# Norms, slot-row loads, bulk fills and VectorE preparation moved to other places in a two-layer transformer kernel

### What is the reference?

```python
mx = split(silu(c) @ w_mod[l] + b_mod[l], 6)          # mc likewise, from c_ctx
hx = rmsnorm(zx, norm1_g[l]) * (1 + mx[1]) + mx[0]    # hc likewise
q, i, ff, fb, g, dq, dkv, ga, gb = split_in(h @ w_in[l])
# gated linear attention, 4 heads, forward (ff) and backward (fb):
#   logf = log(lb + (1 - lb) * sigmoid(f)); k = 1 - f; chunked scan with exp(cumsum(logf))
a = readout(o_fwd + o_bwd, g)
m = softmax attention, 8 heads, low-rank q and kv, rotary keys (latent attends to context and latent)
z = z + mx[2] * ((sigmoid(ga) * (a @ w_pa) + sigmoid(gb) * (m @ w_pb)) @ w_o)
h = rmsnorm(z, norm2_g[l]) * (1 + mx[4]) + mx[3]
# router: 16 experts in 4 groups, best group, its best 2 experts, weights normalised
z = z + mx[5] * sum_of_2(w * ((silu(h @ w_gate[e]) * (h @ w_up[e])) @ w_down[e]))
```

### What was edited?

- Layer 0: the squares, their sum, the root and the product of Z with it come ahead of the first modulation products on ScalarE, TensorE and VectorE; VectorE then does the modulation itself. The first norm factor has a place of its own (`RS1`), and the gate weights' products wait for their rest by chunk of 1024.
- Constants not needed at first are loaded behind the first four modulation units, and the masks come as bytes.
- The fills of the slot buffers go out behind the units q, g and dkv of layer 0, two at each, where they all stood behind gb0.
- Preparation of the level steps (1 - f, logarithm, running sums) comes for direction 0 ahead of the rotary keys, for direction 1 among the steps of direction 0, for which K and the decay factors have a buffer for each direction.
- Second norm: squares and their sum among the output projections; VectorE modulates the last two tiles; two chunks of expert 0's up weights are split early in layer 0. The ranks of the router are done in fewer products.
- Experts: the slot rows are loaded by ScalarE's queue, one expert earlier; down weights are read as `(p k) n` in place of `(k p) n`.
- The end of a layer: four units of the next layer are loaded around the last two stores, ff of the next layer is rounded before the picks are weighed, `z_ready` counts tiles, and the sum of squares follows tile by tile.

```diff
+            for dst, src in ((rope, "k_rope"), (masks, "k_masks"), (before_m, "k_before"), (slot_no, "k_slot"), (pair, "k_pair")):
+                sp.dma_start(dst[tuple(slice(None) for _ in dst.shape)], a[src]).then_inc(S("later_consts"), 16)
+            sp.dma_start(wr[:], a["w_router"].rearrange("(k p) n -> p k n", p=P)).then_inc(S("later_consts"), 16)
...
-                    if units[n - 1][0] == ("gb0", 0):
-                        sp.wait_ge(*at("consts", "g", N_CONSTS))
-                        for rows, r in ((slots_in, 0), *((slots_out, r) for r in range(1, ROUNDS_OF_SLOTS))):
+                    place = FILL_BEHIND.index(units[n - 1][0]) if units[n - 1][0] in FILL_BEHIND else None
+                    if place is not None:
+                        sp.wait_ge(*at("later_consts", "g", N_LATER))
+                        fills = [(slots_in, 0), *((slots_out, r) for r in range(1, ROUNDS_OF_SLOTS))]
+                        for rows, r in fills[2 * place:2 * place + 2]:
                             sp.dma_start(rows.rearrange("(e r p) d -> r p e d", r=ROUNDS_OF_SLOTS, p=CAP)[r],
                                          rope[0:CAP, :, :].rearrange("p s t -> p (s t)").unsqueeze(1).to_broadcast([CAP, NE, D])) \
...
+                previous = ["gate", "up", "down", "gate"]
+                for first_units in (2, 0) if l + 1 < DEPTH else ():
+                    for _ in range(2):
+                        load(n, l + 1, nb)
+                        n += 1
+                    if first_units:
+                        store(last, 0)
+                if l + 1 == DEPTH:
+                    store(last, 0)
                 store(last, 1, "y_all_stored")
-                previous = ["gate", "up", "down", "gate"]
-            sp.wait_ge(*at("fin_rows", "g", 4))
...
+            sum_squares(("ssq1", 0), 0, "sq1", slice(0, T))
+            for i, unit in enumerate(MODS_EARLY):
+                for k in range(KD):
+                    mod_product(unit, k)
+                if i:
+                    mod_turn(MODS_EARLY[i - 1])
+            mod_turn(MODS_EARLY[-1])
...
-                pe.wait_ge(*at("unit_lo", l, CHUNKS))
                 for k in range(KD):
+                    pe.wait_ge(*at("unit_lo", l, k // 2 + 1))
...
+                def sum_square(k):
+                    if k == 0:
+                        claim(("ssq2", l))
+                    pe.wait_ge(*at("sq2", l, k + 1))
+                    x = mm(banks[:, bank["ssq2", l], some], ones[:, :], SQ[:, k % 2, some], start=(k == 0), stop=(k == KD - 1))
+                    if k < KD - 1:
+                        x.then_inc(S("sq2_used", l), 1)
+                    else:
+                        full(x, ("ssq2", l))
...
                         late_project(("y", l, m), "o1", slice((m - 4) * P, (m - 3) * P), some, H_late_hi, mix_lo)
+                        for k in ((0, 1), (2, 3), (4,), (5, 6))[m - 4]:
+                            sum_square(k)
...
+            act.wait_ge(*at("eps", "g", 1))
+            for k in range(KD):
+                act.wait_ge(*at("z_loaded", "g", k + 1))
+                if k >= 2:
+                    act.wait_ge(*at("sq1_used", 0, k - 1))
+                fn(SQ[:, k % 2, :], Z[:, k, :], ACT.Square).then_inc(S("sq1", 0), 1)
+            rsqrt(RS1, ("ssq1", 0), 0, "rs1", D, slice(0, T))
...
+                    if k == 3:
+                        for c in range(UP_EARLY[l]):
+                            act.wait_ge(*at("up_in0", l, 16))
+                            fn(w_hi["up"][:, c * 1024:(c + 1) * 1024], w_raw["up"][0][:, c * 1024:(c + 1) * 1024], ACT.Copy) \
+                                .then_inc(S("w_hi", l), 1)
...
+                def load_slots(j, p):
+                    act.dma_start(xs_tok[0:CAP, :], slots_in[rows_of(j, p), :]).then_inc(S("slots_landed", l), 16)
...
+                if l + 1 < DEPTH:
+                    act.wait_ge(*at("down_used", l, nb * NE))
+                    round_unit("ff", l + 1)
...
+            dve.wait_ge(*at("rs1", 0, 2))
+            for k in range(KD):
+                vv.tensor_tensor(H[:, k, :], Z[:, k, :], RS1, ALU.mult).then_inc(S("h1_n", 0), 1)
...
+                lag = 3 if l else 2
+                for k in range(KD + lag):
+                    if l and k < KD:
+                        vv.tensor_tensor(H[:, k, :], Z[:, k, :], RS1, ALU.mult).then_inc(S("h1_n", l), 1)
+                    elif k < KD:
+                        dve.wait_ge(*at("h1_n", 0, k + 1))
+                        for v in range(2):
+                            s = slice(v * NCTX, (v + 1) * NCTX)
+                            vv.tensor_scalar(H[:, k, s], H[:, k, s], gainA[:, 0, 0, k, v:v + 1], modT[:, 0, k, v:v + 1],
+                                             ALU.mult, ALU.add).then_inc(S("h1", 0), 1)
+                    if k >= lag:
...
+                def take_gates(d, h):
+                    vv.tensor_scalar(K[d][:, h, :], F[d][:, h, :], -1.0, 1.0, ALU.mult, ALU.add).then_inc(S("k_gate", l), 1)
+                def sum_gates(d, h):
+                    dve.wait_ge(*at("logf", l, d * HEADS + h + 1))
+                    for c in range(TILES):
+                        b = F[d][:, h, c * P:(c + 1) * P]
+                        b = b if d == 0 else b[:, ::-1]
+                        x = vv.tensor_tensor_scan(b, ones[:, :], b, 0.0, ALU.mult, ALU.add)
+                    x.then_inc(S("b_ready", l), 1)
+                for h in range(HEADS):
+                    take_gates(0, h)
+                dve.wait_ge(*at("h_back", l, KD))
+                vv.memset(att[0][:, :, :], 0.0).then_inc(S("att_zero", l), 1)
+                for h in range(HEADS):
+                    sum_gates(0, h)
...
-                    for h in range(HEADS):
-                        act.wait_ge(*at("k_gate", l, d * HEADS + h + 1))
-                        fn(F[d][:, h, :], F[d][:, h, :], ACT.Ln).then_inc(S("logf", l), 1)
                     for n, (m, h) in enumerate(STEPS):
                         act.wait_ge(*at("exponent", l, d * len(STEPS) + n + 1))
-                        v = Ex[:, n % 4, some].rearrange("p (b s m) -> p b s m", s=2, m=m)
+                        v = Ex[d][n % 3][:, some].rearrange("p (b s m) -> p b s m", s=2, m=m)
                         qs = 1 - d
                         fn(v[:, :, 1 - qs, :], v[:, :, 1 - qs, :], ACT.Exp, scale=-1.0)
                         fn(v[:, :, qs, :], v[:, :, qs, :], ACT.Exp).then_inc(S("decay", l), 1)
...
+                        if d == 0:
+                            if i == 4:
+                                vv.memset(att[1][:, :, :], 0.0).then_inc(S("att_zero", l), 1)
+                            if i in KEYS_AT:
+                                take_gates(1, KEYS_AT[i])
+                            if i in SUMS_AT:
+                                sum_gates(1, SUMS_AT[i])
...
+                for k in range(BY_DVE, KD):
+                    dve.wait_ge(*at("h2_n", l, k + 1))
+                    for v in halves:
+                        s = slice(v * NCTX, (v + 1) * NCTX)
+                        vv.tensor_scalar(H[:, k, s], H[:, k, s], gainA[:, l, 1, k, v:v + 1], modT[:, l, 24 + k, v:v + 1],
+                                         ALU.mult, ALU.add).then_inc(S("h2_n", l), 1)
...
+                def into_z(i):
+                    v = halves[i]
                     dve.wait_ge(*at("y_turned", l, i + 1))
                     s = slice(v * NCTX, (v + 1) * NCTX)
                     for k in range(KD):
-                        vv.scalar_tensor_tensor(out=Z[:, k, s], in0=banks[:, 4 * i + k // 2, k % 2 * NCTX:(k % 2 + 1) * NCTX],
-                                                scalar=modT[:, l, 40 + k, v:v + 1], in1=Z[:, k, s], op0=ALU.mult, op1=ALU.add)
-                vv.tensor_copy(small[:, 6, 0:1], small[:, 4, 0:1]).then_inc(S("z_ready", l), 1)
...
+                sum_rows(0)
+                sum_rows(1)
+                if n > 2:
+                    sum_rows(2)
+                    into_z(0)
+                    sum_rows(3)
+                into_z(len(halves) - 1)
```

More of the change, by code:

```diff
@@ L57 @@
 OUT_AT = {2 + i: i for i in range(4)}
+KEYS_AT = {6 + 4 * h: h for h in range(HEADS)}
+LOG_AT = {7 + 4 * h: h for h in range(HEADS)}
+SUMS_AT = {9 + 4 * h: h for h in range(HEADS)}
 MODS = [(l, j) for l in range(DEPTH) for j in range(12)]
@@ L381, in bass_hybrid_transformer @@
                [OL_r[:, k * T:(k + 1) * T] for k in range(2)]
-        unit_hi = [arena_r[:, 3 * 2048:5 * 2048], OL_r[:, 2 * T:10 * T]]
+        unit_hi = [[arena_r[:, i * 2048 + c * 1024:i * 2048 + (c + 1) * 1024] for i in (1, 3) for c in range(2)],
+                   [OL_r[:, 2 * T + c * 1024:2 * T + (c + 1) * 1024] for c in range(CHUNKS)]]
         H_late_hi = [VG_r[:, (4 + k) * T:(5 + k) * T] for k in range(4)] + [OL_r[:, (4 + k) * T:(5 + k) * T] for k in range(4)]
@@ L520, in store, with behind @@
                     sp.dma_start(slots_out[rows_of(j, p), :], yd[0:CAP, :]).then_inc(S(signal, l), 16)
```

(72 more changed lines are left out.)

164 lines of the change are left out of this document (77 added, 87 removed).

### What did one profiled run look like?

The page is one execution under the profiler, slowest core; times in us unless marked ns, Lnnn a source line. Parts: engine busy times, 40 slices in busy tenths (PEclk is TensorE's granted clock), DMA queues, the critical chain, the costliest instruction groups (busy, mean ns, idle before and its releaser), DMA issues.

```text
span 1950.1 us, 21942 instructions
## 1 busy us (share of the span) xinstructions
PE 1663.4 (85%) x7884; PEld 1177.0 (60%) x7884; DVE 1077.1 (55%) x1811; ACT 857.2 (44%) x1378; POOL 157.3 (8%) x126
## 2 busy tenths in 40 slices
PE   4899797888996993899999489886899949999993
PEld 2686465635664672677776278455578836776662
DVE  2211398737512324799997221379351148999982
ACT  2621153425401215677876352144240046777762
POOL 0440000002000002000000334000100010000000
PEclk8899998989998996999999699998899979999996
DMA  9312064428892423899995713171312547999972
GB/s 358 115 57 86 0 217 149 141 96 267 268 293 83 172 102 126 302 383 389 403 390 223 266 44 100 43 260 45 130 44 87 214 178 296 370 371 384 365 269 73
DMA packets 104788, 397.88 MB, mean 204 GB/s; under 512 B 5452, under 2 KB 10246, under 8 KB 96390
## 3 DMA queue, kind: packets, MB, share of 16 engines
q1 hardware_dynamic: 101254, 384.24, 54.4%
q0 software_dynamic: 3456, 12.58, 1.7%
HBM read 339.14 MB, written 57.67 MB: 203 GB/s over the span
## 4 chain that ended last, share of the span: by engine, by line
PE 70%; DMA 12%; DVE 11%; ACT 3%; issue 2%; POOL 1%; SPq 1%; POOLq 0%; DVEq 0%; ACTq 0%
PE banks L672 13%; PE banks L664 13%; DMA arena<-slots_in 7%; PE banks L988 5%; PE banks L989 5%; PE banks L990 5%; PE banks L790 3%; PE banks L650 3%; PE banks L1017 2%; PE banks L1018 2%; PE banks L1019 2%; PE banks L615 2%; DMA W<-in_w_mod 2%; DMA W<-in_w_in 2%; PE banks L878 2%
## 5 line engine op out<-in xcount | busy, mean ns | idle before, releaser
L988 PE MATMUL banks<-W_r,arena_r 128*96 128x512 f32 x384 | 155.8, 406 | 3.4 <-ACT arena_r L1302 3.4
L1856 DVE TENSOR_TENSOR W_r<-W,H_r 128x1024 fp32r<-128x1024 f32 x128 | 148.1, 1218 | 4.6 <-ACT H_r L1296 3.0
L790 PE MATMUL banks<-arena 128*128 128x128 f32 x672 | 104.4, 300 | 53.8 <-DVE arena L1680 53.5
L790 PEld LDWEIGHTS banks<-arena 128*128 128x128 f32 x672 | 89.0, 205 | 83.0 <-issue 74.2
L664 PE MATMUL banks<-H,W 128*128 128x256 f32 (+2 forms) x448 | 132.3, 455 | 6.4 <-DVE H L1549 3.7
L1296 ACT ACTIVATE H_r<-W 128x1024 fp32r<-128x1024 f32 x128 | 124.8, 1058 | 0.0
L664 PEld LDWEIGHTS banks<-H,W 128*128 128x128 f32 (+1 forms) x448 | 84.2, 190 | 52.3 <-issue 41.8
L1753 DVE TENSOR_TENSOR arena<-banks,arena 128x512 f32<-128x512 f32 (+1 forms) x32 | 17.8, 558 | 172.4 <-ACT arena L1260 172.4
L989 PE MATMUL banks<-H_r,arena_r 128*96 128x512 f32 x256 | 103.6, 405 | 0.0
L990 PE MATMUL banks<-H_r,arena_r 128*96 128x512 f32 x256 | 102.8, 401 | 0.0
L1260 ACT ACTIVATE arena<-banks 128x512 f32<-128x512 f32 (+1 forms) x32 | 15.7, 490 | 196.5 <-PE banks L672 115.6
(11 more groups left out here) (311 smaller groups left out, 3844.9 us busy)
## 6 DMA issues: line engine op xcount, KB each, us to landing
W<-in_w_gate_e SPq DMA_DIRECT2D x32, 2048.0 KB, 12.5
W<-in_w_mod SPq DMA_DIRECT2D x24, 2048.0 KB, 8.4
W<-in_w_in SPq DMA_DIRECT2D x18, 2048.0 KB, 13.8
W<-in_w_up_e SPq DMA_DIRECT2D x16, 2048.0 KB, 12.2
W<-in_w_down_e SPq DMA_DIRECT2D x16, 2048.0 KB, 12.3
VG<-in_w_up_e SPq DMA_DIRECT2D x16, 2048.0 KB, 12.6
arena<-in_w_down_e SPq DMA_DIRECT2D x16, 2048.0 KB, 11.8
slots_out<-rope_sb SPq DMA_DIRECT2D x5, 6144.0 KB, 59.1
```

The source lines that it names most:

```text
L790: x = mm(o[:, s], QKd[:, n % 2, s], QKd[:, n % 2, s], start=True, stop=True)
L988: mm(o, xsT_hi[p][:, k, :], lo[:, k, :], start=(k == 0), stop=False)
L1856: vv.tensor_tensor(w_lo[name][p][:, w], w_raw[name][p][:, w], w_hi[name][:, w].bitcast(F32), ALU.subtract) \
```

### What were the times without the change?

| what | before |
|---|---|
| median of 3 runs | 1964.86 us (1962.4 to 1975.4) |
| the profiled execution | 1951.92 us, span 1950.1 us |
| TensorE (PE) matmul busy | 1663.4 us, 85% of the span |
| VectorE (DVE) busy | 1077.1 us, 55% |
| ScalarE (ACT) busy | 857.2 us, 44% |
| granted TensorE clock, mean | 0.929 of full speed |
| DMA | 397.88 MB, mean 204 GB/s |
| chain that ended last | PE 70%, DMA 12%, DVE 11%, ACT 3% |

### What was predicted before the run?

Inside its stages the kernel was taken as bound by TensorE, with removable time in its waits between them. Terms of 101 us, less 10 for new waits, gave 1965 - 91 = 1874 us, range 1842 to 1912.

### What happened to the run time?

The kernel now needs 4.4% less time.

The changed kernel takes 1879.15 us (median of 4 runs, 1878.55 to 1885.35), the kernel before 1965.11 us (median of 4, 1962.4 to 1975.4): a ratio of 0.956, 95% interval 0.9521 to 0.96, or 86 us less. The profiled executions have spans of 1950.1 and 1877.4 us, 72.7 us apart: the one of before (1951.92 us) is quicker than each of its timed ones, so the traces place 72.7 us and the other 13 are not placed.

The account below looks back on a forecast made before the run.

Parts of the forecast that it names:

- Level steps: Both layers' level steps: moving VectorE's preparation gives 9 and 8 us for direction 0, 4 us a layer for direction 1.
- The term for direction 0 in layer 0: Layer 0's level steps: most of direction 0's preparation moves ahead, under projections where VectorE has room; 9 us.
- layer 1's two: Layer 1's level steps: 8 us from direction 0's preparation moved ahead, 4 us from direction 1's spread out.
- The step that VectorE holds the steps up: Level steps: direction 1's preparation spreads over steps where VectorE already holds TensorE up; only 4 us a layer come back.
- Fills: Bulk stores ahead of late weights: moved among the projections, where the queue has room, their 17.1 us wait goes; 17 us.
- The feared delay of the projection weights: Projections, weights g and later: fills ahead stall TensorE some 35 us at each of three places; slower by over 1%: 0.02.
- Start: Kernel's start: sum of squares fills the modulation products' weight wait, division no longer waits, queue carries less ahead; 19 us.
- Before the experts of layer 0: Second sum of squares among output projections, up weights split early, modulation shared: 15 us, and 4 us in layer 1.
- End of layer 0: Layer 0's end: picks land sooner with less weight traffic, 6 us; next sum of squares overlaps additions into Z, 7 us.
- Loops and kernel's end: Slot rows issued by ScalarE, rarely waited for inside the expert loops: 3 us; the kernel's end: 5 us.
- new waits: Whole kernel: waits that removed ones had hidden; 10 us taken back from the summed gain.

### Why the prediction came out right, and where its terms were off

**The outcome.** Forecast were 1874 us within 1842 to 1912; measured were 1879.15. The main cause is as forecast: TensorE's work did not change (1663.4 us before, 1661.4 after), its idle time fell by 70.7 us. Two moves carry most of it, each shown by undoing it alone. With the preparation of the level steps back in its old place the kernel took 1904.8 us, 25.7 more, and TensorE waited 53.0 us for VectorE again in place of 32.4. With the six bulk fills of the slot buffers back in one block ahead of the late projection weights it took 1900.13 us, 21.0 more, with one wait of 24.3 us for those weights.

**Level steps: 25 us forecast, 25.0 found, in other shares.** The forecast was 9 us for direction 0 and 4 for direction 1 in layer 0, and 8 and 4 in layer 1; the traces show 9.8 and 15.2 us for the two layers. With direction 1's preparation alone put back in front of its steps the stretch grew by 3.2 us in layer 0 and 6.8 in layer 1. With direction 0's put back as well it grew by another 4.3 and 9.4, so that 7.5 and 16.2 us are shown to come from this work. The term for direction 0 in layer 0 was thus about twice too large, layer 1's two were too small, and that the sum fits is luck. The step that VectorE holds the steps up, so that spread work comes back only in part, holds in layer 0. In layer 1, with half the queries, VectorE is busy for 91.1 of 118.1 us against 129.9 of 144.9, which fits more room for the spread work; no run tested that apart.

**Fills: 17 us forecast, 17.6 found.** The wait itself went from 17.1 to 1.7 us; the other 2.1 us are TensorE's busy time in this stretch (79.6 to 77.5 us), at a granted clock of 1.00 for 0.91. The feared delay of the projection weights did not come: the projections took 159.0 us for 158.6, though the DMA engines were busy for 0.87 of them where it had been 0.17.

**Start: 19 us forecast, 9.7 found. This term was mis-sized, as it left out a collision.** The sum of squares did move out of the way. But the modulation of the normalised state, now VectorE's and due at once, fell beside GpSimd's four subtractions for the gate weights, which before had run while VectorE was idle (it had nothing to do from 44.6 to 60.8 us). A modulation took 2563 ns there against 407 ns. With these subtractions, and layer 1's, on VectorE instead, the first gate product came at 49.7 us, 15.3 earlier than in the kernel before, and the kernel took 1872.33 us. The other 3.7 us of the forecast no run accounts for.

**Before the experts of layer 0: 15 us forecast, 2.4 found (3.3 gained from router to slot rows, 0.7 lost before the router, 0.2 lost in the loop). This step failed.** It counted the 7.5 us of the second sum of squares as saved because it would run among the output products. It is TensorE's own work, and from the first output product to the router TensorE had been idle for only 5.7 us of 58.1. With the sum in one block again the stretch took 1.9 us more (60.7 against 58.8), of which 1.7 are idle time of TensorE. The two chunks of up weights split early saved nothing: the loop took 300.6 us for 300.4. That the router's stretch became no shorter at all goes with a lower granted clock (0.94 for 0.99) in this execution. In layer 1, for 4 us forecast, the two stretches before the experts gave 1.1 us.

**End of layer 0: 13 us forecast, 4.3 found.** Six were for the picks, and they came: the last row was weighed 19.1 us after the last store, where it had been 25.9, and the DMA engines were busy for 0.29 of this stretch where it had been 0.69. Seven were for the next sum of squares under the additions into Z, and here the step failed: from that weighing to layer 1's first product it took 27.2 us for 24.7. The sum does start earlier, 1.3 us behind the last transposes for 5.1. But GpSimd's subtractions for layer 1's gate weights ran beside the row sums, three of which took 2.7 to 3.2 us instead of 1.28; with them on VectorE the whole stretch took 43.2 us instead of 46.3. The last row sum now also stands behind eight additions into Z (3.2 us), and the sum of squares is no shorter (10.34 us for 9.31): TensorE is busy for all of it, the first half at a granted clock of 0.50.

**Loops and kernel's end: 3 + 5 us forecast, 5.8 + 5.7 found in the traces.** In layer 1's loop seven waits for slot rows, 7.3 us in all, are gone. With the down weights' old layout (four pieces of 4 KB for each partition in place of one of 16 KB) and 104,789 packets for 92,501 they stayed away (1880.59 us), so the long pieces did not do it. At the kernel's end the last sum of squares starts 5.7 us after the last weighing for 8.5, and TensorE's wait for the last products with the norm fell from 4.3 to 1.8 us; no run undid either.

**The sum.** The terms add up to 101 us, of which 10 were taken off for new waits; the traces show 72.7. So the forecast of 91 is 18 too large: the moved sum of squares, the collision of VectorE with GpSimd and the overlap at the end of layer 0 cost more than the 10. The medians moved by 86 us, as the profiled execution of the kernel before was quicker than each of its timed ones. Why it was, no run here tells. That 1874 lies only 5 us from 1879.15 is thus luck and no merit of the terms.

### What carries over to other kernels?

Ask of each piece that is moved "under" other work whose time it takes there: VectorE's preparation ahead of the level steps left TensorE's projections as long as they were (159.0 us for 158.6), TensorE's sum among TensorE's products had 5.7 us of idle time to go to at most. When an engine's work comes earlier, look at what the other engines do in the new place: VectorE had been idle beside GpSimd's subtractions, and 5.7 of the 15.3 us to be had at the start were lost once it worked beside them. Bulk stores belong where the DMA engines have room (0.17 busy in these projections before), and their old place costs more the faster the rest becomes: a wait of 24.3 us in the changed kernel, 17.1 in the one before.

### What did the runs show of the hardware?

**VectorE's operations on the on-chip memory stretch beside GpSimd's subtractions.** The order in time on both engines at the end of layer 0 in the changed kernel (start us, us, what):

```profile
1049.82 1.28 DVE L2049 SCALAR_TENSOR_TENSOR H<-VG,pick_w,H 128x1024 f32<-128x1024 f32 x1 [12.45 <-ACT H L1440]
...
1051.99 11.46 POOL L1474 TENSOR_TENSOR W_r<-W,arena_r 128x1024 fp32r<-128x1024 f32 x4
1052.60 6.14 DVE L2049 SCALAR_TENSOR_TENSOR H<-VG,pick_w,H 128x1024 f32<-128x1024 f32 x2 [1.50 <-ACT H L1440]
...
1058.67 3.21 DVE L2058 SCALAR_TENSOR_TENSOR Z<-banks,modT,Z 128x256 f32<-128x256 f32 x8
...
1061.81 2.73 DVE L2049 SCALAR_TENSOR_TENSOR H<-VG,pick_w,H 128x1024 f32<-128x1024 f32 x1
```

The two row sums in 6.14 us took 2.84 and 3.23. In the kernel before the four subtractions ran beside sixteen additions into Z:

```profile
1105.49 6.35 DVE L1935 SCALAR_TENSOR_TENSOR Z<-banks,modT,Z 128x256 f32<-128x256 f32 x16
...
1106.64 9.85 POOL L1400 TENSOR_TENSOR W_r<-W,arena_r 128x1024 fp32r<-128x1024 f32 x4 [15.29 <-ACT arena_r L1133]
```

Row sums, with two inputs in the on-chip memory, slow down beside GpSimd. Additions into Z, one input of which comes from TensorE's banks, do not: eight take 3.21 us, and 3.22 in the kernel without GpSimd's work there. The Trainium skill, page "SBUF — State Buffer", section "Who interferes with whom", says that the two engines share a pair of ports as an exclusive lock, which VectorE needs for its two-port modes and for two inputs from that memory. The trace agrees: operations with two inputs there stretch, the product of the gains too (2178 ns for 174), and the additions with one do not. The modulations, with one such input, stretch as well (2563 ns for 407); no run here shows in which mode they ran. GpSimd can lose time as well: four subtractions take 11.46 us beside the row sums, for 9.83 at the start of the kernel before with VectorE idle. Beside the modulations at the start of the changed kernel they take 9.81, so there VectorE alone lost.

**The granted clock of the expert loop differs between executions.** The same loop of layer 1, with the fills put back and with ff's rest on VectorE:

```profile
1561.70:1859.00 297.30, 289.06 (x1344) 205.89 (x1344) 264.63 (x280) 217.21 (x264) 0.00 (x0) 0.99 0.89 343
```

```profile
1540.10:1842.80 302.70, 294.38 (x1344) 209.14 (x1344) 264.90 (x280) 217.21 (x264) 0.00 (x0) 0.96 0.87 337
```

VectorE's and ScalarE's work is equal to 0.3 us; at 0.96 for 0.99 of the clock TensorE is busy 5.3 us longer and the loop takes 5.4 us more. In the kernel before the time does not always follow the clock: two executions of 1960.4 and 1980.6 us both have a mean clock of 0.927. With two such loops, medians of three or four runs are no finer than some 5 us here, and effects below that are read from stretches of the traces.
